# Conditioning weights in slabs of K, accumulated per column group and turned by VectorE in 32x32 blocks

**Trace summary.** One profiled execution on the slowest core, in us unless ns is written; L12 is line 12 of the kernel. 1 busy time (PEld: TensorE's weight loads), 2 busy tenths in 40 slices (PEclk: granted clock), 3 DMA queues, 4 the chain that ended last, 5 costly groups with the idle time before them and its releaser, 6 DMA issues.

```text
span 885.7 us, 17229 instructions
## 1 busy us (share of the span) xinstructions
PE 843.8 (95%) x6830; PEld 748.5 (85%) x6830; DVE 463.4 (52%) x723; ACT 350.0 (40%) x501; POOL 255.4 (29%) x309
## 2 busy tenths in 40 slices
PE   5899999999999999999988889989899999999997
PEld 3789898998899989988766657559799999999996
DVE  1644343343333466844687997646854444444354
ACT  2432333243222367355534424263663333432340
POOL 2030000000010130999999999600200000000120
PEclk9999999999999999999999999999999999999998
DMA  9978786879956553515999999998424454643421
GB/s 300 348 232 260 221 268 221 262 228 308 337 179 209 177 162 104 172 61 173 343 363 311 372 357 373 349 354 283 143 96 143 145 158 156 189 131 134 164 72 60
DMA packets 181108, 197.46 MB, mean 223 GB/s; under 512 B 11908, under 2 KB 161658, under 8 KB 181030
## 3 DMA queue, kind: packets, MB, share of 16 engines
q1 hardware_dynamic: 171949, 187.94, 65.2%
q10 hardware_dynamic: 8800, 8.43, 3.0%
q0 software_dynamic: 288, 0.14, 0.1%
HBM read 193.67 MB, written 3.17 MB: 222 GB/s over the span
## 4 chain that ended last, share of the span: by engine, by line
PE 81%; DVE 8%; DMA 5%; ACT 2%; issue 2%; SPq 1%; POOL 1%; DVEq 0%; ACTq 0%; POOLq 0%
PE bank L1673 20%; PE bank L1675 19%; PE bank L1674 19%; PE bank L1962 5%; PE bank L1640 3%; PE bank L1987 3%; DMA raw<-in_w_ada 2%; PE bank L2071 2%; DVE kT L1426 2%; DMA raw<-in_ffn_wg 1%; PE bank L1629 1%; DMA araw<-in_cache_v 1%; PE bank L1705 1%; DVE yT L1353 1%; PE bank L1699 1%
## 5 line engine op out<-in xcount | busy, mean ns | idle before, releaser
L1132 DVE TENSOR_TENSOR wlo<-raw,whi 128x2048 fp32r<-128x2048 f32 (+1 forms) x80 | 182.7, 2286 | 234.0 <-ACT whi L738 233.8
L1673 PE MATMUL bank<-mh,whi 128*128 128x320 f32 x816 | 257.5, 316 | 0.0
L1675 PE MATMUL bank<-mh,wlo 128*128 128x320 f32 x816 | 252.2, 309 | 0.0
L1674 PE MATMUL bank<-ml,whi 128*128 128x320 f32 x816 | 252.2, 309 | 0.0
L738 ACT CAST whi<-raw 128x2048 fp32r<-128x2048 f32 (+1 forms) x80 | 148.7, 1860 | 229.5 <-PE bank L1675 155.0
L1673 PEld LDWEIGHTS bank<-mh,whi 128*128 128x128 f32 x816 | 153.3, 188 | 10.4 <-issue 10.3
L1674 PEld LDWEIGHTS bank<-ml,whi 128*128 128x128 f32 x816 | 153.5, 188 | 0.1
L1675 PEld LDWEIGHTS bank<-mh,wlo 128*128 128x128 f32 x816 | 153.3, 188 | 0.0
L1673 PE MATMUL bank<-hh,whi 128*128 128x320 f32 x352 | 111.2, 316 | 0.0
L1674 PE MATMUL bank<-hl,whi 128*128 128x320 f32 x352 | 109.4, 311 | 0.0
L1675 PE MATMUL bank<-hh,wlo 128*128 128x320 f32 x352 | 109.4, 311 | 0.0
(11 more groups left out here) (295 smaller groups left out, 1125.7 us busy)
## 6 DMA issues: line engine op xcount, KB each, us to landing
araw<-in_w_ada SPq DMA_DIRECT2D x28, 1024.0 KB, 5.2
raw<-in_ffn_wg SPq DMA_DIRECT2D x22, 1024.0 KB, 7.2
raw<-in_ffn_wu SPq DMA_DIRECT2D x22, 1024.0 KB, 7.4
raw<-in_ffn_wd SPq DMA_DIRECT2D x16, 1024.0 KB, 4.9
raw<-in_cache_k SPq DMA_DIRECT2D x56, 256.0 KB, 5.0
raw<-in_cache_v SPq DMA_DIRECT2D x42, 256.0 KB, 7.2
raw<-in_w_in SPq DMA_DIRECT2D x10, 1024.0 KB, 5.1
raw<-in_w_ada SPq DMA_DIRECT2D x8, 1024.0 KB, 12.5
```

What stands on the lines that cost most here:

```text
L1132: dve.tensor_tensor(wl(slot_w(phase, u))[:, 0:size], landed(phase, u)[:, 0:size], wh(slot_w(phase, u))[:, 0:size].bitcast(F32), ALU.subtra ...
L1673: pe.matmul(bank[:, b, 0:T], wh(slot)[:, c], h_, start=(start and n == 0), stop=False)
L1674: pe.matmul(bank[:, b, 0:T], wh(slot)[:, c], l_, start=False, stop=False)
L1675: ins = pe.matmul(bank[:, b, 0:T], wl(slot)[:, c], h_, start=False, stop=(stop and n == len(parts) - 1))
```

**Old kernel.**

| | before |
|---|---|
| median of the timed runs | 888.19 us |
| span of the profiled execution | 885.7 us |
| TensorE busy (matmuls) | 843.8 us, 95% |
| VectorE busy | 463.4 us, 52% |
| ScalarE busy | 350.0 us, 40% |
| conditioning products after the first eight units (L1640) from 30 to 380 us | x448 instructions, mean 385 ns |
| turns (L1629) from 30 to 380 us | x124 instructions, mean 242 ns |
| VectorE product of gate and up, 320 columns read from a bank (L1208) | mean 488 ns |
| ScalarE copy of `rows`, 256 columns read from a bank (L755) | 0.36 to 0.37 us |
| VectorE bias addition into `adaT`, 18 columns (L1152) | 0.17 us |
| loads of `w_ada` into `araw` | 28 of 1 MB, 5.2 us from issue to landing |

**Reference program.**

```python
ada = (jax.nn.silu(c) @ w_ada + b_ada).reshape(c.shape[0], 3, 3, D_MODEL)

def mod(t, i):
    return t * (1.0 + ada[:, i, 1, None, :]) + ada[:, i, 0, None, :]

def post(t, y, i):
    return _layernorm(DEEPNORM_ALPHA * t + ada[:, i, 2, None, :] * y, ln_g[i], ln_b[i])

x = post(x, 0.5 * _swiglu(mod(x, 0), f1g, f1u, f1d), 0)
m, st = mixer(mod(x, 1))
x = post(x, m, 1)
x = post(x, 0.5 * _swiglu(mod(x, 2), f2g, f2u, f2d), 2)
```

**Patch.** The 28 conditioning units after the first eight are cut along K instead of along the output columns. A unit is now two chunks of K by 1024 columns (a slab); four of them make one part, the 1024 columns of one vector of the conditioning. Group g of 32 output partitions takes columns 32g to 32g+31 of every 128, through a strided view, and all four slabs accumulate in one bank (6, for the last part 0). When the fourth slab is through, VectorE turns the bank in 32x32 blocks into `rows` and adds the bias for all eight chunks at once (`ada_part`). The copies by ScalarE and the two turning matmuls are gone for these units. The first slab of a part waits until the part before has left the bank. `ada_part` stands in VectorE's program behind the low half of the next unit, at pairs 2, 4, 6, 8 and 10 and at units 2 and 10 of the down stage; down unit 3, which writes bank 6, waits for part 7. The loads of a pair in the first up stage are issued two pairs ahead, behind the two slabs of the current pair.

```diff
 FOLD = 32
 ADA_ORDER = [0, 4, 1, 5, 2, 6, 3, 7]
+SLABS = 4
 DN_CHUNKS = (8, 8, 6)
...
     return ADA_DN + u // 2
+
+
+ADA_DONE = {2: 6, 10: 0}
...
             for pair in range(3):
-                body(pair, pair)
+                body(pair, pair, 0)
             with eng.Fori(0, 3) as g:
-                body(3 + 2 * g, 3)
-                body(4 + 2 * g, 4)
-            body(9, 9)
-            body(10, 10)
+                body(3 + 2 * g, 3, g)
+                body(4 + 2 * g, 4, g)
+            body(9, 9, 0)
+            body(10, 10, 0)
+
+        def part_of(a_, g=0):
+
+
+            return a_ // SLABS + g
...
                 return w[0].rearrange("(k p) c -> p k c", p=P)[:, :, c]
-            def load_ada(a, a_):
+            def load_ada(a, a_, g=0):
                 if a_ >= ADA0 + 2:
                     sp.wait_ge(ada_used, a - 1)
-                sp.dma_start(araw[:, a_ % 2, :].rearrange("p (k c) -> p k c", c=UC), cols(i["w_ada"], bass.ds(UC * a, UC))).then_inc(ada_in[a_ % 2], 16)
+                n = 2 * (a_ % SLABS)
+                sp.dma_start(araw[:, a_ % 2, :].rearrange("p (k c) -> p k c", c=D),
+                             cols(i["w_ada"], bass.ds(D * part_of(a_, g), D))[:, n:n + 2, :]).then_inc(ada_in[a_ % 2], 16)
...
                 load(phase, u, w[:, 8 * third:8 * third + n, UC * nb:UC * nb + UC], n * UC, w_free(phase, u))
-            def load_up(phase, ffn):
-
-                def body(pair, pair_):
-                    for x, w in enumerate((i[f"ffn{ffn + 1}_wg"], i[f"ffn{ffn + 1}_wu"])):
-                        load(phase, 2 * pair_ + x, cols(w, bass.ds(UC * pair, UC)), NCH * UC, w_free(phase, 2 * pair + x, 2 * pair_ + x))
-                        if ffn == 0 and pair_ == 10 and x == 1:
-                            down_weights(0, 0)
-                            down_weights(0, 1)
-                        if ffn == 0 and pair_:
-                            load_ada(ADA0 + 2 * pair + x, ADA0 + 2 * pair_ + x)
-                    if ffn == 0 and pair_ == 0:
-                        for x in range(2):
-                            load_ada(ADA0 + x, ADA0 + x)
-                up_pairs(sp, body)
-
-            load_up(UP1, 0)
+            def load_pair(phase, ffn, pair, pair_):
+
+                for x, w in enumerate((i[f"ffn{ffn + 1}_wg"], i[f"ffn{ffn + 1}_wu"])):
+                    load(phase, 2 * pair_ + x, cols(w, bass.ds(UC * pair, UC)), NCH * UC, w_free(phase, 2 * pair + x, 2 * pair_ + x))
+
+            def load_first_up(pair, pair_, g):
+
+
+                for x in range(2):
+                    load_ada(ADA0 + 2 * pair + x, ADA0 + 2 * pair_ + x, g)
+                if pair_ < 9:
+                    load_pair(UP1, 0, pair + 2, pair_ + 2)
+                elif pair_ == 9:
+                    down_weights(0, 0)
+                    down_weights(0, 1)
+
+            load_pair(UP1, 0, 0, 0)
+            load_pair(UP1, 0, 1, 1)
+            up_pairs(sp, load_first_up)
             down_weights(0, 2)
...
             for u in range(2, WOUT[2]):
                 load(WOUT, u, cols(i["w_out"], slice(UC * u, UC * u + UC)), NCH * UC, (v_used, 24 + u + 1))
-            load_up(UP2, 1)
+            up_pairs(sp, lambda pair, pair_, g: load_pair(UP2, 1, pair, pair_))
             store_values()
...
                     if ffn == 0 or pair_:
                         hi_next(2)
-                    if ffn == 0:
-                        ada_rows(ADA0 + 2 * pair, ADA0 + 2 * pair_)
                     hi_next(3)
...
                         for q in range(4, NCH):
                             next_x(1, q)
-                    if ffn == 0:
-                        ada_rows(ADA0 + 2 * pair + 1, ADA0 + 2 * pair_ + 1)
                 up_pairs(act, body)
...
             def down(phase, nxt, n):
                 for u in range(phase[2]):
-                    if phase is DN1 and u % 2 == 0:
-                        ada_rows(down_ada(u), down_ada(u), b=0)
                     if u + SLOTS < phase[2]:
...
                                   par1[:, bass.ds(at, 2)].unsqueeze(2).to_broadcast([P, 2, 9]), ALU.add).then_inc(ada_out, 1)
+            def ada_part(part, b):
+
+
+                dve.wait_ge(ada_used, SLABS * part + SLABS)
+                dve.transpose(rows[:, 0, :], bank[:, b, 0:UC]).then_inc(ada_flip, 1)
+                dve.wait_ge(ada_flip, part - 1)
+                dve.tensor_tensor(adaT[:, bass.ds(NCH * part, NCH), :], rows[:, 0, :].rearrange("p (n r) -> p n r", r=QG)[:, :, 0:9],
+                                  par1[:, bass.ds(NCH * part, NCH)].unsqueeze(2).to_broadcast([P, NCH, 9]), ALU.add).then_inc(ada_out, SLABS)
+
             def half_gate(sub):
...
                     if ffn == 0 or pair_:
                         lo_next(2)
-                    if ffn == 0 and pair_:
-                        ada_turn(ADA0 + 2 * pair - 1, ADA0 + 2 * pair_ - 1)
+                    if ffn == 0 and pair_ and pair_ % 2 == 0:
+                        ada_part(part_of(ADA0 + 2 * pair_ - 1, g), 6)
                     for cc in range(2):
                         dve.wait_ge(sr, 2 * pair + cc + 1)
                         dve.wait_ge(*((ur, pair + 1) if cc == 0 else (w_used, phase[0] + 2 * pair + 2)))
                         if pair_:
                             dve.wait_ge(hlr, 2 * pair + cc - 1)
                         dve.tensor_tensor(tmp[:, 2 + cc, :], bank[:, 2 + cc, 0:T], tmp[:, cc, :], ALU.mult).then_inc(hr, 1)
-                    if ffn == 0:
-                        ada_turn(ADA0 + 2 * pair, ADA0 + 2 * pair_)
                     lo_next(3)
...
                     elif nxt is not None and not last:
                         lo(nxt, u + SLOTS - phase[2])
-                    if phase is DN1 and u % 2 == 0:
-                        ada_turn(down_ada(u), down_ada(u), b=2)
+                    if phase is DN1 and u in ADA_DONE:
+                        ada_part(part_of(down_ada(u)), ADA_DONE[u])
                     if third == 2:
...
             lo(UP1, 1)
             up(0, UP1, DN1)
-            ada_turn(ADA_DN - 1, ADA_DN - 1)
             dve.wait_ge(ada_out, 12)
...
                 ins.then_inc(ada_used, 1)
-            def ada_later(a, a_, b=4):
-
-                ada_product(a, a_, araw[:, a_ % 2, :], (ada_in[a_ % 2], 8 * (a - a_) + ada_count(a_)), b)
+            def ada_later(a, a_, b=6):
+
+
+                pe.wait_ge(ada_in[a_ % 2], 8 * (a - a_) + ada_count(a_))
+                s = a_ % SLABS
+                if s == 0:
+                    pe.wait_ge(ada_out, a)
+                slab = araw[:, a_ % 2, :].rearrange("p (k n q) -> p k n q", k=2, n=NCH)
+                for kk in range(2):
+                    for g in range(4):
+                        q = slice(QG * g, QG * g + QG)
+                        ins = pe.matmul(bank[q, b, 0:UC].rearrange("p (n q) -> p n q", q=QG), cT[:, 2 * s + kk, :], slab[:, kk, :, q],
+                                        start=s == 0 and kk == 0, stop=s == SLABS - 1 and kk == 1)
+                ins.then_inc(ada_used, 1)
...
                                 ins = product(2 * x + cc, slot_w(phase, u_), cc, m_parts(range(NCH)))
                                 ins.then_inc((gr, ur)[x] if cc == 0 else w_used, 1)
-                            if ffn == 0 and cc == 0 and (pair_ or x):
-                                ada_turn(ADA0 + u - 1, ADA0 + u_ - 1)
                         if ffn == 0:
                             ada_later(ADA0 + u, ADA0 + u_)
                 up_pairs(pe, body)
-                if ffn == 0:
-                    ada_turn(ADA_DN - 1, ADA_DN - 1)
...
                     nb, third = down_unit(u)
                     if ffn == 0 and u % 2 == 0:
-                        ada_later(down_ada(u), down_ada(u), b=0)
+                        ada_later(down_ada(u), down_ada(u), b=6 if part_of(down_ada(u)) == 7 else 0)
                     if ffn == 0 and nb == 1 and third == 0:
-                        pe.wait_ge(ada_out, ADA_DN)
+                        pe.wait_ge(ada_out, 32)
                     pe.wait_ge(w_lo, phase[0] + u + 1)
...
                         if u == 7 and cc == 0:
                             shift(2 * ffn)
-                    if ffn == 0 and u % 2 == 0:
-                        ada_turn(down_ada(u), down_ada(u), b=2)
...
             pe.wait_ge(w_lo, WIN[0] + 2)
+            pe.wait_ge(ada_out, ADAN)
             modulated_products([(2 * u + cc, slot_w(WIN, u), cc, (win_mm, w_used)[cc]) for u in range(2) for cc in range(2)], 8, 8)
```

More of the change, by code:

```diff
@@ L379, in build @@
         par_t, x_t, c_zero, c_silu, par_ready, x_in = (sem(n) for n in ("par_t", "x_t", "c_zero", "c_silu", "par_ready", "x_in"))
-        ada_row, ada_t, ada_out = (sem(n) for n in ("ada_row", "ada_t", "ada_out"))
+        ada_row, ada_t, ada_flip, ada_out = (sem(n) for n in ("ada_row", "ada_t", "ada_flip", "ada_out"))
         m_ready, mh_ready, ml_ready, ax_ready, y_ready = (sem(n) for n in ("m_ready", "mh_ready", "ml_ready", "ax_ready", "y_ready"))
```

(2 more changed lines are left out.)

**Forecast.** TensorE was taken to bound the kernel through the first up stage. 888.2 less 14 saved, plus 27.5 and 5 of waits, 1 at the start and 5 of clock, gave 912.7 us; predicted 912, range 900 to 923.

**After the run.** New time over old: 1.0392, so slower.

The changed kernel took 924.25 us (median of 4 runs, 921.59 to 925.04) against 888.58 us (887.64 to 890.91) for the kernel before on the same chip: 1.0392 times as long, 95% interval 1.0372 to 1.0412, or 35.7 us more. The profiled executions differ by 34.1 us.

A forecast was written before the change was run, and what follows sets the result against it.

The forecast's parts named there:

- The waits: TensorE idle until VectorE empties the bank: 5.5 us at each of five up-stage pairs (27.5 us), 5 us at down unit 3.
- The clock: Lower TensorE clock because of the six gaps at the bank: 5 us, within 0 to 10.
- The saving: First up stage: 28 turns leave TensorE (12.3 us), as does the turn that waited 2.03 us for ScalarE; about 14 us saved.
- The start: At the start, conditioning loads queued behind two more up loads may cost 1 us.
- The other side: Bank emptying not held behind the cast, finishing under other work; only the saving left, 874 us; chance of faster 0.06.

**Why the prediction was right in its cause and too low in its size.**

The change lets all conditioning products of a part (four slabs, each two chunks of K, 256 rows, by 1024 columns) accumulate in one bank, which VectorE must empty before the next part. The main cause of the measured loss is where VectorE does so: behind the low half of the next weight unit, and so behind ScalarE's cast, which waits for the unit that TensorE has just ended. TensorE waits six times for the bank, 32.2 us in all (five times in the up stage and once at unit 3 of the down stage), and its clock falls behind these gaps, which costs up to 18.3 us more. With the emptying moved ahead of the low half, and everything else of the change kept, the kernel took 874.54 us instead of 924.25, 14.6 us less than the kernel before.

- The waits: right. Five of 5.5 us and one of 5 us were forecast from the Silu, the cast of 1.91 us and the low half of 2.29 us, and 27.1 us in five and 5.1 us in one were measured. The turn of the bank by VectorE, for which the forecast had only a bound of 0.49 us, took 0.44 us. By the Trainium skill, page "VectorE: DVE Perf Modes", section "The three transpose paths", VectorE can turn only blocks of 32x32; the change lays out its sums so that this suffices, and the trace's 0.44 us for 128 x 256 shows that the turn is not what costs.
- The clock: the step that failed. The forecast put the clock lost behind six gaps at 5 us, within 0 to 10; it was too low by 13 us, and with it the sum. With the six waits filled by idle matmuls, so that they lasted about as long but the clock stayed full, the kernel took 905.92 us, 18.3 us less than the changed kernel. The trace shows it for one gap: the grant is 0.51 for 5.9 us behind it, a matmul takes 0.267 for 0.147 us, and 2.6 us are lost. The five such gaps and 2.0 us at down unit 3 make 14.7 us, and 1.5 us follow the wait for the first slab; some 2 us of the 18.3 have no row and lie within the spread of the runs. The forecast had one early window to go by, 4 us at 0.66 behind 1.8 us of idleness. That alone is 1.4 us a gap (4 us times 0.34), 8 us for six and not 5. A row nearer to the case was in the trace of before: behind its wait of 2.03 us at the end of the up stage, the window from 234 to 240 us has a clock of 0.73 (length, busy us of TensorE's matmuls and weight loads, VectorE, ScalarE and GpSimd, granted clock, DMA share, GB/s):

```profile
226.00:234.00 8.00, 5.97 (x59) 4.52 (x58) 3.38 (x5) 3.00 (x5) 0.00 (x0) 0.99 1.07 365
234.00:240.00 6.00, 6.00 (x32) 6.00 (x33) 0.49 (x3) 0.26 (x1) 0.00 (x0) 0.73 1.10 349
```

  A gap of 2 us already cost 1.6 us (6 us times 0.27), and six of 5 us could not be expected to cost under 1 us each. The Trainium skill, page "TensorE: Matmul & The Clock Gate", section "Terms", puts the penalty at the throttled time times the share of pulses withheld. An estimate by that rule: the up stage, 226.4 us at 0.92, lost 18 us and the 4.8 us of slow matmuls behind the down gap another 2.4, together 20 us. The runs gave 18.3 and the timeline 16.2 us; the rule counts too much here, since the low clock begins up to 0.9 us before a gap ends (grant 0.50 from 87.4 to 88.3 us), where nothing runs, and a slow matmul took 1.8 times as long and not twice.
- The saving: nearly right. 28 turns at 0.44 us were to be gone. Between two slab products without a wait lie 8.24 us (99.18 and 107.42 in the timeline of the changed kernel) where 8.69 us lay before (150.92 and 159.61), 0.45 us less. The wait of 2.03 us and about 1.6 us of slow clock behind it went too, and the latter was not counted in the forecast. With the bank emptied first and the first slabs loaded early, which takes out both costs of the change, the kernel took 870.91 us against 889.14: a saving of 18.2 us for the forecast 14. Some 2 us of it have no row; they lie within the interval of that ratio (0.9765 to 0.9837, or 14.5 to 20.9 us).
- The start: 1 us was forecast for conditioning loads queued behind two more weight loads; measured were 2.6 us of wait for the first slab and 1.5 us of slow clock behind it. Loading the first two slabs ahead of the second pair's weights gave back 3.6 us.
- The other side: the forecast named 874 us for the case that the emptying is not held behind the cast. That case did not occur by itself; with the emptying moved there, the kernel took 874.54 us. That the number agrees so closely is partly luck: about 18 us saved less 3.6 us lost at the start, where the forecast had 14 us saved and nothing lost.
- The sum as measured: 32.2 of waits, 18.3 of clock and 2.6 for the first slab are 53.1 us (the 18.3 hold the clock behind the first slab's wait too); less 35.7 us of difference, that leaves 17.4 us of saving, close to the 18.2 us measured directly. Against the forecast that is 13 us more of clock, 1.6 us more at the start, and 3 us more of saving, which hid part of the miss. That the waits cause the loss was shown from both ends: taken out of the changed kernel they give back 49.7 us, and put into the kernel before, without any slab, they cost 42.7 us.

**What to carry to other kernels.**

When an accumulator has one bank, ask in which place of the consumer's program the emptying stands, and what that place waits for. Here, with the order mended, the last slab was through 7 us before the bank was needed again (75.96 and 83.13 us), and a place behind work that itself waits for TensorE made a closed loop of it; two lines exchanged were worth 50 us. Price a gap in TensorE by its idleness and by the slow stretch behind it: here 5.4 and 2.6 us, half as much again.

**What the runs showed of the hardware.**

- The slow stretch behind a gap does not follow the gap's length. In the changed kernel it was 0.51 for 5.9 us behind a gap of 5.4 us. In the kernel before with waits put in, it was 0.71 over 5.9 us behind a gap of 5.1 us, but 0.52 over 5.9 us behind one of 4.1 us.
- Short gaps cost clock in some executions and not in others. A gap of 2.0 us was followed by 0.73 from 234 to 240 us in the kernel before, and the wait of 2.6 us for the first slab by 0.64 over 4.6 us in the changed kernel; the same wait, of 2.5 us, was followed by 1.00 in the kernel with filler in its other waits.
- Matmuls of no use kept the clock: with 34 of them in each of the six waits the up stage had a grant of 1.00 over 212.1 us, where the same stage with idle waits had 0.92 over 226.4 us. They made this kernel, which waits six times, 18.3 us faster, but the waits themselves, 31 us, are the larger part and remain.
- DMA packets of 4 KB for 1 KB (21,500 fewer in all) did not show in the time of a stage in which TensorE does not wait for transfers: its step from one conditioning product to the next shortened by 0.45 us, the time of the turn that was taken out.
